# Tokens in parts of 320 and 256 instead of 288 and 288 in the dense outputs of a decoder layer

**Profile.** How to read it: one execution, slowest core, us unless ns; L and a number is a source line. 1 busy time by engine, 2 the same in 40 slices (tenths; PEclk the granted TensorE clock), 3 DMA queues, 4 the chain that set the end, 5 groups by cost and what they waited for, 6 DMA issues and landing times.

```text
span 1061.2 us, 20906 instructions
## 1 busy us (share of the span) xinstructions
PE 1010.1 (95%) x8486; PEld 970.0 (91%) x8486; DVE 700.3 (66%) x1148; ACT 452.9 (43%) x872; POOL 160.4 (15%) x242
## 2 busy tenths in 40 slices
PE   6799999999999999999999989799999999999994
PEld 6799888988999998889999988799999999999993
DVE  5932466446778789756646588888887886632446
ACT  3633455443445554225222266555455455311221
POOL 2612000012065454510000120000000000000004
PEclk9999999999999999999999999999999999999998
DMA  9446221236322222442322453033233332323432
GB/s 286 98 128 233 61 59 42 60 96 198 106 74 68 61 62 60 127 124 66 94 81 80 140 151 88 21 99 100 81 111 89 87 113 75 115 74 91 137 97 90
DMA packets 167454, 106.73 MB, mean 101 GB/s; under 512 B 12072, under 2 KB 161248, under 8 KB 167344
## 3 DMA queue, kind: packets, MB, share of 16 engines
q1 hardware_dynamic: 161584, 85.01, 28.3%
q0 software_dynamic: 5120, 18.03, 5.4%
q10 hardware_dynamic: 656, 2.36, 0.6%
HBM read 99.42 MB, written 6.95 MB: 100 GB/s over the span
## 4 chain that ended last, share of the span: by engine, by line
PE 79%; DVE 12%; ACT 4%; issue 3%; DMA 1%; POOL 1%; SPq 1%; DVEq 0%; ACTq 0%; POOLq 0%
PE bank L870 13%; PE bank L871 12%; PE bank L872 12%; PE bank L963 7%; PE bank L966 7%; PE bank L965 7%; PE bank L920 3%; PE bank L918 3%; PE bank L919 3%; DMA w_raw<-in_w_mem_kv 1%; ACT w_hi L1537 1%; DVE decay_q L2191 1%; ACT probs L1586 1%; PE bank L986 1%; PE bank L1074 1%
## 5 line engine op out<-in xcount | busy, mean ns | idle before, releaser
L870 PE MATMUL bank<-x_lo,w_hi 128*128 128x288 f32 x864 | 263.2, 305 | 5.3 <-ACT w_hi L1537 3.0
L871 PE MATMUL bank<-x_hi,w_lo 128*128 128x288 f32 x864 | 254.5, 295 | 0.0
L872 PE MATMUL bank<-x_hi,w_hi 128*128 128x288 f32 x864 | 254.4, 294 | 0.0
L870 PEld LDWEIGHTS bank<-x_lo,w_hi 128*128 128x128 f32 x864 | 162.8, 188 | 14.1 <-issue 11.3
L871 PEld LDWEIGHTS bank<-x_hi,w_lo 128*128 128x128 f32 x864 | 162.4, 188 | 0.1
L872 PEld LDWEIGHTS bank<-x_hi,w_hi 128*128 128x128 f32 x864 | 162.1, 188 | 0.0
L785 DVE TENSOR_TENSOR w_lo<-w_raw,w_hi 128x1024 fp32r<-128x1024 f32 x82 | 102.3, 1251 | 63.4 <-ACT w_hi L1537 63.2
L1537 ACT ACTIVATE w_hi<-w_raw 128x1024 fp32r<-128x1024 f32 x88 | 92.5, 1054 | 62.3 <-PE bank L872 38.8
L963 PE MATMUL bank<-x_sum_lo,pair_hi 128*128 128x288 f32 x320 | 95.4, 298 | 7.0 <-DVE hidden L1973 3.5
L966 PE MATMUL bank<-x_sum_hi,pair_hi 128*128 128x288 f32 x320 | 94.9, 297 | 0.0
L785 DVE TENSOR_TENSOR w_lo_out<-w_raw_out,w_hi_out 128x1024 fp32r<-128x1024 f32 (+1 forms) x30 | 35.3, 1178 | 70.1 <-ACT w_hi_out L1537 69.8
(11 more groups left out here) (341 smaller groups left out, 2489.2 us busy)
## 6 DMA issues: line engine op xcount, KB each, us to landing
w_raw<-in_w_in SPq DMA_DIRECT2D x46, 512.0 KB, 3.9
up_weights<-in_w_ffn_in SPq DMA_DIRECT2D x20, 512.0 KB, 4.0
gate_weights<-in_w_ffn_in SPq DMA_DIRECT2D x20, 512.0 KB, 5.1
w_raw_out<-in_w_ffn_out SPq DMA_DIRECT2D x20, 512.0 KB, 4.0
w_raw<-in_w_o SPq DMA_DIRECT2D x14, 512.0 KB, 3.8
w_raw<-in_w_mem_kv SPq DMA_DIRECT2D x8, 512.0 KB, 5.9
mem_ring<-in_mem_k_s POOLq DMA_DIRECT2D x8, 512.0 KB, 4.8
mem_ring<-in_mem_v_s POOLq DMA_DIRECT2D x8, 512.0 KB, 4.3
```

The costliest lines, as they stand in the source:

```text
L870: pe.matmul(bank[:, 0:n], wh, lo, start=(i == 0), stop=False)
L871: pe.matmul(bank[:, 0:n], wl, hi, start=False, stop=False)
L872: mm = pe.matmul(bank[:, 0:n], wh, hi, start=False, stop=(i == len(parts) - 1))
```

**Timings so far.**

| What | Before |
|---|---|
| Measured time | 1064.31 us |
| Profiled execution, span | 1061.2 us |
| TensorE matmul busy (PE) | 1010.1 us (95%), 8486 matmuls |
| Weight loads busy (PEld) | 970.0 us (91%) |
| VectorE busy (DVE) | 700.3 us (66%) |
| ScalarE busy (ACT) | 452.9 us (43%) |
| Chain that ended last | PE 79%, DVE 12%, ACT 4% |

**Task.**

```python
proj = x @ w_in                                   # queries, keys, gates: 4352 and more columns
mix = g0 * (o_sw @ w_up_sw) + g1 * (o_h @ w_up_hg) + g2 * (o_m @ w_up_mx)
h = layer_norm(ALPHA * x + mix @ w_o, ln1_w, ln1_b)
ff_gate, ff_up = split(h @ w_ffn_in)
y = layer_norm(ALPHA * h + (silu(ff_gate) * ff_up) @ w_ffn_out, ln2_w, ln2_b)
```

**Change tried.** The two parts become 320 and 256 columns, through `HALVES`, wherever a dense output, its eviction, its gate, its layer norm or its split is tiled. The pairs keep 288 and 288. Some buffers get the larger width; the tiles of the RMS norm are laid out by head in place of by head and half. The number of matmuls and weight loads, the order of the work and the transfers stay.

```diff
 TH = T // 2
+HALVES = ((0, 320), (320, T))
...
+def half_cols(half):
+    return slice(*HALVES[half])
+
+def half_width(half):
+    return HALVES[half][1] - HALVES[half][0]
...
         def moving(key, k):
             kind, _, half = key
-            cols = slice(half * TH, half * TH + TH)
+            cols = half_cols(half)
...
-                n = MEM if kind == "mem" else TH
+                n = MEM if kind == "mem" else half_width(half)
...
-                        bank = banks[half]
+                        bank = banks[half][:, 0:half_width(half)]
...
-                            pe.matmul(bank[:, 0:TH], wh, lo, start=(i == 0), stop=False)
-                            pe.matmul(bank[:, 0:TH], wl, hi, start=False, stop=False)
-                            mm = pe.matmul(bank[:, 0:TH], wh, hi, start=False, stop=(i == len(parts) - 1))
+                            pe.matmul(bank, wh, lo, start=(i == 0), stop=False)
+                            pe.matmul(bank, wl, hi, start=False, stop=False)
+                            mm = pe.matmul(bank, wh, hi, start=False, stop=(i == len(parts) - 1))
...
-                        y = Y[ln][:, c, half * TH:half * TH + TH]
-                        dve.tensor_tensor(y, y, BANK[mb][:, 0:TH], ALU.subtract)\
+                        y = Y[ln][:, c, half_cols(half)]
+                        dve.tensor_tensor(y, y, BANK[mb][:, 0:half_width(half)], ALU.subtract)\
...
-                        for i in range(0, 8, 2):
-                            ins = act.activation(RRS[:, i:i + 2, :], RRS[:, i:i + 2, :], ACT.Ln, bias=EPS[:, 1:2],
+                        for i in range(4):
+                            ins = act.activation(RRS[:, i, :], RRS[:, i, :], ACT.Ln, bias=EPS[:, 1:2],
                                                  scale=float(D // P))
```

More of the change, by code:

```diff
@@ L488, in build_decoder_layer @@
         EBL = sb("exp_b_last", [P, 4, NB], F32)
-        EX = [sb(f"exp{i}", [P, TH], F32) for i in range(2)]
-        VT = sb("values_to_turn", [P, 4, P], F32, place["at"] - 2 * TH * 4)
+        ex0 = place["at"]
+        EX = [sb(f"exp{i}", [P, max(TH, half_width(i))], F32) for i in range(2)]
+        VT = sb("values_to_turn", [P, 4, P], F32, ex0)
         sg0 = place["at"]
-        SG = [sb(f"gate{i}", [P, TH], F32) for i in range(4)]
+        SG = [sb(f"gate{i}", [P, max(TH, half_width(i % 2))], F32) for i in range(4)]
         FT = [sb(f"to_turn{i}", [P, T], F32, sg0 + 4 * T * i) for i in range(2)]
@@ L543, in build_decoder_layer @@
         KTM = [sb(f"k_tokens{i}", [P, P], F32) for i in range(2)]
[L544 to L547, removed]
+        RRS = sb("rms_rstd", [P, 4, T], F32, hs)
+        RSQ = sb("rms_squares", [P, 2, T], F32, hs + 4 * T * 4)
+        MASK_ROWS = sb("masks", [P, 576], F32)
         BLOCK_MASK = MASK_ROWS[:, 0:192].rearrange("p (l t) -> p l t", l=6)
@@ L576, in build_decoder_layer @@
         even0, odd0 = arena, proj0 + 2 * KT * T * 4
-        SQR = sb("squares", [P, KT, TH], F32, squares0)
+        SQR = [sb(f"squares{i}", [P, KT, half_width(i)], F32, squares0) for i in range(2)]
         W2ROW = sb("ln2_w_rows", [P, D], F32, odd0)
@@ L816, in sig_dst @@
             kind, idx, half = key
-            cols = slice(half * TH, half * TH + TH)
+            cols = half_cols(half)
             if kind in ("hq", "hg", "hf"):
                 return {"hq": HQ, "hg": HG, "hf": HB}[kind][:, idx, cols]
-            return SG[2 * (idx % 2) + half][:]
+            return SG[2 * (idx % 2) + half][:, 0:half_width(half)]
         def level_view(ap, m):
@@ L892, in turn_y @@
                     for half in range(2):
-                        if t0 < TH * half + TH and t0 + n > TH * half:
+                        if t0 < HALVES[half][1] and t0 + n > HALVES[half][0]:
                             pe.wait_ge(y_ready, Y_NO[2, half, c])
@@ L1275, in _ @@
                         bank = take((V_, T1_)[half], "rms", h, half)
-                        pe.matmul(bank[:, 0:TH], ONES[:], RSQ[:, 2 * (h % 2) + half, :], start=True,
+                        pe.matmul(bank[:, 0:half_width(half)], ONES[:], RSQ[:, h % 2, half_cols(half)], start=True,
                                   stop=True).then_inc(rms_sum, 1)
@@ L1282, in _ @@
                     pe.wait_ge(tiles_summed, SUM_NO[ln, half])
-                    pe.matmul(bank[:, 0:TH], ONES[:], EX[half][:], start=True, stop=False)
+                    n = half_width(half)
+                    pe.matmul(bank[:, 0:n], ONES[:], EX[half][:, 0:n], start=True, stop=False)
                     pe.wait_ge(y_ready, Y_NO[ln, half, c])
-                    pe.matmul(bank[:, 0:TH], ONES[:], Y[ln][:, c, half * TH:half * TH + TH], start=False,
+                    pe.matmul(bank[:, 0:n], ONES[:], Y[ln][:, c, half_cols(half)], start=False,
                               stop=True)\
@@ L1291, in _ @@
                     bank = take(T0_, "var", ln, half)
-                    pe.matmul(bank[:, 0:TH], ONES[:], EX[half][:], start=True, stop=True).then_inc(var_ready, 1)
+                    n = half_width(half)
+                    pe.matmul(bank[:, 0:n], ONES[:], EX[half][:, 0:n], start=True, stop=True).then_inc(var_ready, 1)
                 elif what == "parts":
@@ L1299, in _ @@
                         pe.wait_ge(squared, 16 * (ln - 1) + 8 * half + c + 1)
-                        mm = pe.matmul(bank[own, 0:TH], ONES[:, 0:32], SQR[:, c, :], start=(c < 4), stop=(c >= 4),
+                        mm = pe.matmul(bank[own, 0:n], ONES[:, 0:32], SQR[half][:, c, :], start=(c < 4), stop=(c >= 4),
                                        skip_group_check=True)
@@ L1484, in _ @@
                         pool.wait_ge(tiles_summed, last_sum[half])
-                    cols = slice(half * TH, half * TH + TH)
+                    cols = half_cols(half)
                     y = Y[ln]
-                    pool.tensor_tensor(EX[half][:], y[:, 0, cols] if second else EX[half][:], y[:, c, cols], ALU.add)\
+                    ex = EX[half][:, 0:half_width(half)]
+                    pool.tensor_tensor(ex, y[:, 0, cols] if second else ex, y[:, c, cols], ALU.add)\
                         .then_inc(tiles_summed, 1)
@@ L1542, in main @@
                 b = main_bank(key)
-                bank = BANK[b][:, 0:TH]
-                cols = slice(half * TH, half * TH + TH)
+                n = half_width(half)
+                bank = BANK[b][:, 0:n]
+                cols = half_cols(half)
                 if kind == "mem":
@@ L1558, in main @@
                     ex_use[half] += 1
-                    act.activation(EX[half][:], bank, ACT.Exp, scale=-1.0).then_inc(bank_free[b], 1)
+                    act.activation(EX[half][:, 0:n], bank, ACT.Exp, scale=-1.0).then_inc(bank_free[b], 1)
                 elif kind in SILU or kind[:4] == "gate":
@@ L1734, in pair_snap @@
                     out_saved(act, ("fu", 1, 1))
-                copy(dst[:], src[:, 0:TH]).then_inc(snapped, 1)
+                copy(dst[:, 0:TH], src[:, 0:TH]).then_inc(snapped, 1)
             for s in SCHEDULE:
@@ L1755, in _ @@
                         act.wait_ge(hidden_ready, HID_NO[half, q - 1])
-                    act.activation(SG[2 + half][:], SG[half][:], ACT.Silu).then_inc(pair_silu, 1)
+                    act.activation(SG[2 + half][:, 0:TH], SG[half][:, 0:TH], ACT.Silu).then_inc(pair_silu, 1)
                 elif what == "hidden_hi":
@@ L1856, in _ @@
                         bank = (V_, T1_)[half]
-                        copy(RRS[:, 2 * h + half, :], BANK[bank][:, 0:TH]).then_inc(bank_free[bank], 1)
+                        copy(RRS[:, h, half_cols(half)], BANK[bank][:, 0:half_width(half)]).then_inc(bank_free[bank], 1)
                 elif what == "rms":
@@ L1861, in _ @@
                         saved(act, "rms", 3, 1)
-                        for i in range(0, 8, 2):
-                            ins = act.activation(RRS[:, i:i + 2, :], RRS[:, i:i + 2, :], ACT.Ln, bias=EPS[:, 1:2],
+                        for i in range(4):
+                            ins = act.activation(RRS[:, i, :], RRS[:, i, :], ACT.Ln, bias=EPS[:, 1:2],
                                                  scale=float(D // P))
                         step(ins)
-                    act.activation(RRS[:, 2 * h:2 * h + 2, :], RRS[:, 2 * h:2 * h + 2, :], ACT.Exp, scale=-0.5)\
+                    act.activation(RRS[:, h, :], RRS[:, h, :], ACT.Exp, scale=-0.5)\
                         .then_inc(rms_rstd, 1)
@@ L1876, in _ @@
                             saved(act, "mean", ln, half)
-                        act.activation(SQR[:, c, :], Y[ln][:, c, half * TH:half * TH + TH], ACT.Square)\
+                        act.activation(SQR[half][:, c, :], Y[ln][:, c, half_cols(half)], ACT.Square)\
                             .then_inc(squared, 1)
@@ L1883, in _ @@
                     act.wait_ge(parts_ready, 2 * (ln - 1) + half + 1)
-                    act.activation(EX[half][:], BANK[T0_][:, 0:TH], ACT.Copy, scale=D / 32.0).then_inc(bank_free[T0_], 1)
```

(35 more changed lines are left out.)

**After the run.** The kernel now needs 0.61% more time.

The changed kernel took 1073.80 us, the median of 5 runs (1069.76 to 1075.25), against 1064.72 us (1064.14 to 1069.71) for the kernel before on the same chip: a ratio of 1.0061 with a 95% interval of 1.0032 to 1.0089, about 6.5 us slower. The medians lie further apart, 9.1 us. The profiled execution took 1069.76 us at a mean granted clock of 0.990; the four others had 0.986 and took 1073.29 us or more, so a part of the distance between the medians is clock.

What follows compares the result with a forecast made beforehand. TensorE was taken to bound the kernel where the change acts. Couples falling from 264.6 to 254 ns, 2304 times, gain 25 us, less a little for held-back VectorE and ScalarE work: 1042 us, range 1018 to 1063.

Steps and rivals of the forecast that it cites:

- 114 ns for 256 columns: In dense outputs, the 256 half should come to about 114 ns, after 113.6 ns each over eleven memory-projection steps.
- a small overhead that multiples of 64 would have: In dense outputs, only multiples of 64 get 7 ns overhead: 320 columns cost 140.3 ns, the couple 254, gain 25 us.
- the expected gain of 25 us: Middle case over 2304 couples in the dense outputs: 254 ns each against 264.6; other cases gave 12 and 40 us.
- the norms: Layer norm of part 0 grows while that of part 1 shrinks, worth a few microseconds either way.
- The way to the other side: Dense outputs: weight loads hold 256 columns near 117 ns, 320 cost 151, couple 268, kernel about 1072 us; slower: chance 0.15.

**Why the prediction was wrong.**

**Bound.** That TensorE's stream of matmuls bounds the dense stages was right: in the kernel before it is busy for all of the 100 us from 500 to 600, at full granted clock.

**The step that failed: 114 ns for 256 columns, and a small overhead that multiples of 64 would have.** The forecast took the distance between matmuls of 256 columns from eleven steps in the memory projection, 113.6 ns, held the 7 ns over the columns for a property of the width, and gave the same 7 ns to 320 columns (140.3 ns). That made 254 ns for a couple of one wide and one narrow matmul, against 264.6 ns for two of 288. Measured were 119.8 and 146.7 ns, together 266.5. The 7 ns are no property of the width. Three microseconds later the same instructions of the kernel before, same width and same clock, are twelve steps in 1.41 us, 117.5 ns each:

```profile
44.01 0.28 PE L871 MATMUL bank<-mem_hi,w_lo 128*128 128x256 f32 x1
...
45.42 0.28 PE L871 MATMUL bank<-mem_hi,w_lo 128*128 128x256 f32 x1
```

In the dense outputs of the changed kernel 256 columns take 119.8 ns and 320 take 146.7, on the means of the `x` outputs; 288 took 132.5. Over the columns alone at 2.4 GHz (106.7, 133.3 and 120.0 ns) that is 13.1, 13.4 and 12.5 ns: nearly the same amount for each matmul, at all three widths. So a couple costs 266.5 ns where two of 288 cost 265.0, and the expected gain of 25 us did not come: the number of matmuls and of columns is unchanged. The amount is not quite a constant. In the branch products 256 columns take 117.8 ns and 320 take 146.6, 11.1 and 13.3 ns over the columns. Why 256 columns ran at 113.6 ns in one stretch and at 117.5 to 119.8 ns in others was not found.

The Trainium skill, page "TensorE: Matmul & The Clock Gate", section "Back-to-back issue gap", gives the distance between matmuls that are isolated from their weight loads as the columns over 2.4 GHz and about 2.5 ns. By that rule, too, a couple keeps its cost when columns move from one half to the other. The means of the `x` outputs agree with the form; the amount over the columns, where each matmul has a weight load of its own, is 12.5 to 13.4 ns there.

**The 1.5 ns of a couple.** Over the 1200 couples of the projections and gates it is 1.8 us. The outputs of the branches and of `w_o` pay nothing (146.6 + 117.8 = 264.4 ns on the branches), so this is under a third of the loss.

**The main cause of the outcome.** The gain stayed away because unequal parts cost TensorE as much as equal ones, 266.5 ns for a couple against 265.0. What is left is a loss of 0.6%, and it is not in one place but in three stages, which were run one at a time, each against the kernel before. Unequal parts only in the projections, gates and branch products cost 0.28% (0.14 to 0.43), only in the output product with its norm 0.23% (0.05 to 0.41), only in the last product 0.12% (-0.07 to 0.31). That is 0.63% together, known to about 0.3 points, and the whole change is 0.61% (0.32 to 0.89). The last of the three is not clear of zero. With 288 and 288 everywhere and the rest of the change kept, the ratio was 0.9997 (0.9983 to 1.0011), so buffers and layout are not it.

**Output product and last product: wide parts first.** Both run part 0 as a block before part 1, and a chain of norm, split and eviction hangs on the end of part 0. Seven outputs of 24 matmuls at 14.2 ns more put that end back by 2.4 us. The block of narrow parts that follows is shorter by as much, but TensorE only waits longer in it: 1.5 us for `w_lo` where it was 0.4, 3.6 us for `w_hi` where it was 3.0. In the traces, set against the kernel with 288 everywhere and with the clock's share taken out, this stretch costs 2.04 us when it alone is changed and 2.03 us in the changed kernel. With the narrow part first it costs -1.24 us, both when it alone is changed and when all stages are, with the wait for `w_hi` at 1.9 us. In the last product the wait for the weights' low piece grows from 0.2 to 1.1 us, and the trace is 0.9 us longer there, where kernels with 288 in it lose 0.0 to 0.3 us; with the narrow part first everywhere it is 0.3 us shorter. The forecast named the norms, as a few microseconds either way; that was the right size, and it should have been given a sign, since part 0 is the wide one.

**What the times do not bear out.** By the times alone the narrow part first in the output product (1.0020, 1.0005 to 1.0035) is no better than the wide part first (1.0023, 1.0005 to 1.0041), though one trace of each is 3.3 us apart in that stretch. So the order as a cause is shown in the traces and not in the times. The narrow kernel's trace has the clock at half speed more often around its waits, and its runs spread from 1065.28 to 1071.78 us. That this eats the gain of the order in most runs is argued, not shown. The kernel with all parts unequal and the narrow one first took 0.18% (-0.04 to 0.41) over the kernel before.

**Projections.** Of the 3.0 us there, about 1.8 are the couples. A wait for a transfer of the recurrent state was 1.1 us in the changed kernel; in the five kernels with 288 in that stage it was anything from nothing to 0.7 us, so how much of it is the change's is not known. One wait is new. In all three kernels with unequal projections, and in none of the five others, TensorE waits a second time at the start of the gated recurrence, 1.2 us for `decay_q`:

```profile
311.73 0.33 PE L1158 MATMUL bank<-decay_q,decay_k 128*64 128x64 f32 x2 [1.82 <-DVE decay_q L2210]
...
317.33 0.33 PE L1158 MATMUL bank<-decay_q,decay_k 128*64 128x64 f32 x2 [1.22 <-DVE decay_q L2210]
```

It does not make that stretch longer: from 300 to 400 us these kernels lose nothing against the kernel with 288 everywhere (0.00 to -0.06 us). At the same place the five kernels with 288 have the clock at 1.2 GHz for a while, and these three do not (kernel before, then the changed one, granted clock third from the end):

```profile
308.00:318.00 10.00, 8.16 (x145) 7.76 (x146) 9.13 (x15) 5.19 (x10) 8.14 (x15) 0.83 0.15 33
```

```profile
308.00:318.00 10.00, 6.96 (x140) 6.38 (x140) 8.45 (x11) 5.20 (x11) 7.63 (x14) 1.00 0.26 66
```

Whether the one brings about the other was not tried. What the projections cost beyond the couples stays open.

**The way to the other side.** The forecast had put it at 1072 us with 117 ns for 256 columns and 151 for 320. The time came out there (1073.8 us), but by other means and so by luck: 119.8 and 146.7 ns, nearly balanced, and waits on top. The range ended at 1063 us and left out the very case that its text called the strongest, though it gave slower a chance of 0.15.

**What to carry to other kernels.**

Where every matmul costs its columns plus about the same amount, as here, moving columns between two of them gains nothing; only fewer matmuls, or fewer columns, do. Before a rate is taken from a dozen steps of one stage, the same instruction is looked up in a second stretch: here the second one differed by 4 ns, a third of the gain forecast for a couple. And where one part runs ahead of the other and a chain waits for it, the traces here say that a longer first part is a debt that a shorter second part does not pay back.

**What the runs showed of the hardware.**

A stream of identical matmuls holds one of a few distances, at 256 columns 113, 118 or 120 ns at full granted clock, and mostly keeps it for a whole output; in three of the eight outputs of the memory projection of the kernel before, it fell from about 118 to 113 ns within the first steps. The memory projection, whose instructions the change does not touch, ran mostly at 113 to 114 ns in the kernel before and mostly at 117 to 118 in the kernel after. What picks the level was not tried.

The clock at 1.2 GHz for 3.4 us, where TensorE had just waited 3 us, cost 1.4 us. It fell near there in the traces of five of the kernels and not in those of the kernel before, the changed one and the one with only the last product unequal; that alone is a fifth of the difference under study.
